# Splitting a decoder layer over eight cores: two arms' row counts, and the width of the first stage's short projections

**Trace summary.** The page is one execution under the profiler, slowest core; times in us unless marked ns, Lnnn a source line. Parts: engine busy times, 40 slices in busy tenths (PEclk is TensorE's granted clock), DMA queues, the critical chain, the costliest instruction groups (busy, mean ns, idle before and its releaser), DMA issues. The chain is left out here.

```text
span 947.4 us, 15772 instructions; the slowest of 8 cores (872.0 to 947.4 us)
## 1 busy us (share of the span) xinstructions
PE 845.4 (89%) x5916; PEld 740.5 (78%) x5916; DVE 553.4 (58%) x943; ACT 445.8 (47%) x838; POOL 275.1 (29%) x415
## 2 busy tenths in 40 slices
PE   1899989998899997699999898959999999999992
PEld 1898988987787753587877576439899999999992
DVE  2644458979959432335555646624468888873322
ACT  3746774645644641332233333246565555554321
POOL 3340442544661321015433424400222222220001
PEclk9858999999899995799999999559999999999996
DMA  6555544253263410412030000018324454545411
GB/s 203 178 68 139 109 105 125 73 147 78 71 148 77 85 45 0 158 45 89 1 109 1 1 1 1 1 61 307 90 70 154 147 152 148 155 143 161 133 34 57
DMA packets 74970, 91.61 MB, mean 97 GB/s; under 512 B 25289, under 2 KB 59593, under 8 KB 74879
## 3 DMA queue, kind: packets, MB, share of 16 engines
q1 hardware_dynamic: 74879, 90.45, 33.9%
HBM read 76.53 MB, written 13.89 MB: 95 GB/s over the span
## 5 line engine op out<-in xcount | busy, mean ns | idle before, releaser
L2481 PE MATMUL df_b_acc<-df_u_hi,df_w_hi 128*128 128x320 f32 x416 | 130.3, 313 | 0.0
L2481 PE MATMUL df_b_acc<-df_u_hi,df_w_lo 128*128 128x320 f32 x416 | 128.5, 309 | 0.0
L2481 PE MATMUL df_b_acc<-df_u_lo,df_w_hi 128*128 128x320 f32 x416 | 128.5, 309 | 0.0
L1504 PE MATMUL dg_ring<-dx_u,dg_kept 128*128 128x388 f32 (+6 forms) x640 | 117.6, 338 | 0.0
L1504 PEld LDWEIGHTS dg_ring<-dx_u,dg_kept 128*128 128x128 f32 (+1 forms) x640 | 101.7, 185 | 5.9 <-issue 1.1
L1504 PE MATMUL dg_ring<-dx_u,dg_left 128*128 128x388 f32 (+2 forms) x480 | 88.6, 355 | 3.3 <-DVE dg_left L1320 2.0
L1504 PEld LDWEIGHTS dg_ring<-dx_u,dg_left 128*128 128x128 f32 x480 | 85.6, 233 | 4.4 <-issue 2.2
L1946 POOL TENSOR_TENSOR ds_a_row<-ds_a_row,ds_c_row 128x512 f32<-128x512 f32 (+3 forms) x48 | 57.9, 1206 | 99.0 <-DVE ds_c_row L2041 99.0
L2481 PEld LDWEIGHTS df_b_acc<-df_u_lo,df_w_hi 128*128 128x128 f32 x416 | 78.1, 188 | 0.6
L2481 PEld LDWEIGHTS df_b_acc<-df_u_hi,df_w_hi 128*128 128x128 f32 x416 | 78.1, 188 | 0.6
L2481 PEld LDWEIGHTS df_b_acc<-df_u_hi,df_w_lo 128*128 128x128 f32 x416 | 78.1, 188 | 0.0
(11 more groups left out here) (271 smaller groups left out, 1825.6 us busy)
## 6 DMA issues: line engine op xcount, KB each, us to landing
dx_raw<-w_units SPq DMA_DIRECT2D x34, 512.0 KB, 3.9
df_w_more<-w_units SPq DMA_DIRECT2D x34, 512.0 KB, 3.9
dx_raw<-w_in SPq DMA_DIRECT2D x12, 512.0 KB, 4.3
dg_region<-dproj SPq DMA_DIRECT2D x18, 256.0 KB, 4.7
dg_region<-w_in SPq DMA_DIRECT2D x8, 512.0 KB, 6.7
dx_raw<-w_sb SPq DMA_DIRECT2D x8, 512.0 KB, 4.2
dx_raw<-h SPq DMA_DIRECT2D x6, 512.0 KB, 6.1
du_d<-dx_u SPq DMA_DIRECT2D x6, 512.0 KB, 6.2
```

Of the source, the lines that this page charges most:

```text
L1504: last = nc.tensor.matmul(to, weights(tile, wt)[:, k, 0:m], u[:, p, b % 2, k, cols], start=(j == 0), stop=(j == len(parts) - 1))
L2481: last = nc.tensor.matmul(result(r)[:, 0:n], w[:, s, k], right(k, v), start=(first and i == 0), stop=(final and i == len(parts) - 1))
```

**Timings so far.**

- device time, median of 3 runs: 949.58 us (945.26 to 959.85)
- the profiled execution: 951.39 us, span of its slowest core 947.4 us
- spans of cores 0 to 7: 872.0, 947.4, 925.8, 924.4, 874.9, 893.5, 923.7, 928.8 us
- granted clock of cores 0 to 7: 0.944, 0.922, 0.964, 0.921, 0.944, 0.959, 0.921, 0.918
- slowest core (core 1, arm d), busy: PE 845.4 us (89%), PE weight load 740.5, DVE 553.4, ACT 445.8, POOL 275.1
- chain that ended last on it: PE 31%, of it L2481 (products of the third stage) 28%

**Task.**

```python
D_MODEL = 1024; SEQ = 2048; N_META = 16; D_FF = 2816
GDN_HEADS = 4; GDN_DK = 128; GDN_CHUNK = 64; SB_HEADS = 8; SB_DH = 64

def reference(x, meta_tokens, ...):
    h = jnp.concatenate([meta, x], axis=1)
    u = rmsnorm(h, attn_pre_norm[l])
    q_g, k_g, v_g, a_g, b_g, z_g, q_s, k_s, v_s = jnp.split(u @ w_in[l], split_idx, axis=-1)
    y_g = gated_deltanet(q_g, k_g, v_g, a_g, b_g, z_g, ...)   # causal conv, a state carried over chunks of 64, gate silu(z)
    y_s = stick_breaking(q_s, k_s, v_s, sb_norm_w[l])          # strictly causal attention with products of (1 - sigmoid)
    mix = jnp.concatenate([y_g, y_s], axis=-1) @ w_out[l]
    h = h + rmsnorm(mix, attn_post_norm[l])
    f = conv_glu_ffn(rmsnorm(h, ffn_pre_norm[l]), w_ffn_up[l], ffn_conv_w[l], ffn_conv_b[l], w_ffn_down[l])  # 3 taps
    h = h + rmsnorm(f, ffn_post_norm[l])
    return h[:, N_META:]
```

**Modification.** The arms get a width `made`, their `w` rounded up to 64, and the first stage uses it where it used `qw`; the queries that it stores in DRAM are that wide. The second stage still works on `qw` columns: where `made` is smaller it fills the first columns with zeros. Arm d gets 302 rows of its own and arm b 242. So `made` is 320 in arm d, where `qw` was and is 384; in every other arm `made` equals `qw`. The width `w` of arm d goes from 320 to 304 and that of arm b from 228 to 244. Arms d and c begin their blocks with 16 rows fewer (1190 and 1444 rows in all, from 1206 and 1460), and arm b ends at the same row as before. The ranks of arms d and c are other ones.

```diff
--- before.py
+++ after.py
@@ -49,6 +49,7 @@
         self.q_tiles = -(-self.w // P)
         self.by_rows = by_rows
         self.qw = self.q_tiles * P
+        self.made = -(-self.w // 64) * 64
         self.single = len(blocks) == 1
         self.head = self.rows % P
         self.nt = self.rows // P + 1
@@ -67,9 +68,9 @@
 ARMS = [
     Arm("f", [490], False, [(0, 4)], [(0, 4)], [(0, 4)]),
     Arm("e", [382], False, [(0, 2), (2, 4), (4, 7)], [(0, 3), (3, 7)], [(4, 7), (2, 4), (0, 2)]),
-    Arm("d", [318], False, [(0, 2), (2, 4), (4, 7), (7, 10)], [(0, 3), (3, 7), (7, 10)], [(7, 10), (4, 7), (2, 4), (0, 2)]),
+    Arm("d", [302], False, [(0, 2), (2, 4), (4, 7), (7, 10)], [(0, 3), (3, 7), (7, 10)], [(7, 10), (4, 7), (2, 4), (0, 2)]),
     Arm("c", [254], False, [(0, 3), (3, 6), (6, 9), (9, 12)], [(0, 3), (3, 8), (8, 12)], [(9, 12), (6, 9), (3, 6), (0, 3)]),
-    Arm("b", [226], False, [(0, 3), (3, 6), (6, 9), (9, 11), (11, 14)], [(0, 3), (3, 9), (9, 14)],
+    Arm("b", [242], False, [(0, 3), (3, 6), (6, 9), (9, 11), (11, 14)], [(0, 3), (3, 9), (9, 14)],
         [(11, 14), (9, 11), (6, 9), (3, 6), (0, 3)]),
     Arm("a", [126, 126, 126], True, [(0, 3), (3, 6), (6, 9), (9, 11), (11, 14), (14, 17)], [(0, 3), (3, 9), (9, 14), (14, 17)],
         [(14, 17), (11, 14), (8, 11), (5, 8), (2, 5), (0, 2)]),
@@ -121,7 +122,7 @@
 
 
 
-    NT, ROWS, W, QW, HEAD, tile_rows = arm.nt, arm.rows, arm.w, arm.qw, arm.head, arm.tile_rows
+    NT, ROWS, W, QW, HEAD, tile_rows = arm.nt, arm.rows, arm.w, arm.made, arm.head, arm.tile_rows
     NC = NT
     PADDED = NC * P
     ZERO = PADDED - ROWS
@@ -238,16 +239,16 @@
                   "ACT": "P T3 FO SIL T4 O X1 T2 SILQ A3 X2 T5 XS T1 F1 WS A2",
                   "POOL": "ZF ZO TRO ZC C2 F1 QN1 QN2 FO O X1 A2 TR WS XS SE",
                   "SP": "LB FL SPILL XL WL C SO MS SI LC LX ST C2"},
-            "d": {"PE": "T2 FO OT O T1 A1 T4 KS QN2 SP T5 A3 X2 V F1 T3 P",
-                  "DVE": "OT F1 P A1 KS SP D X2 H QN2 A2 FO TO XS U WS V A3",
-                  "ACT": "T5 P T2 X2 XS F1 WS SIL O X1 A2 A3 FO T3 SILQ T1 T4",
-                  "POOL": "QN2 A2 SE XS ZO TR F1 TRO ZC C2 X1 WS FO QN1 O ZF",
-                  "SP": "FL SO LC SI XL C ST MS LB LX WL C2 SPILL"},
-            "c": {"PE": "T3 T2 T1 T4 F1 V A1 SP O T5 OT KS A3 X2 FO QN2 P",
-                  "DVE": "A2 QN2 H TO OT XS V D A3 P KS A1 X2 U F1 SP FO WS",
-                  "ACT": "T5 F1 WS T1 X2 XS P SIL X1 A3 T3 A2 O T4 SILQ FO T2",
-                  "POOL": "A2 O QN1 QN2 ZF FO TR SE WS X1 ZO XS TRO F1 C2 ZC",
-                  "SP": "MS XL C2 ST C SPILL SO FL LB LX SI LC WL"},
+            "d": {"PE": "KS OT V A3 T5 SP O F1 A1 T1 T3 QN2 T2 T4 X2 FO P",
+                  "DVE": "WS U A3 KS A1 FO X2 XS P F1 QN2 TO D V H SP A2 OT",
+                  "ACT": "A2 T3 T5 P XS T1 X2 T4 A3 F1 SIL WS X1 T2 FO SILQ O",
+                  "POOL": "SE C2 X1 WS TR ZO QN2 QN1 ZF O XS FO F1 ZC TRO A2",
+                  "SP": "MS C2 SO LB FL SI LC WL SPILL XL ST LX C"},
+            "c": {"PE": "A3 O T5 V T1 SP OT T4 QN2 T3 KS FO X2 A1 F1 T2 P",
+                  "DVE": "A2 P X2 D H F1 XS SP TO V U OT A1 WS QN2 FO A3 KS",
+                  "ACT": "T5 O A3 P X2 X1 SILQ T4 XS FO A2 F1 SIL T1 T3 T2 WS",
+                  "POOL": "QN1 F1 TRO XS SE A2 ZF X1 WS FO ZO TR ZC QN2 C2 O",
+                  "SP": "XL SO LB LX WL LC FL C2 MS ST SPILL SI C"},
             "b": {"PE": "T4 X2 T3 T1 O KS A3 SP A1 T5 F1 V T2 QN2 OT P FO",
                   "DVE": "H V P D FO TO QN2 KS SP A3 X2 A1 XS U OT WS F1 A2",
                   "ACT": "O T5 F1 P X2 SILQ X1 SIL FO T2 T1 WS T3 A2 XS A3 T4",
@@ -1891,7 +1892,7 @@
 
             for n in range(2, 4):
                 load_w(n)
-            sp.dma_start(q_raw[:], proj_q[8:12].rearrange("t p k -> p t k")).then_inc(q_in, 16)
+            sp.dma_start(q_raw[:, :, QW - arm.made:], proj_q[8:12].rearrange("t p k -> p t k")).then_inc(q_in, 16)
             sp.dma_start(ident[:], ident_d).then_inc(ident_in, 16)
             for tile, dram in consts:
                 sp.dma_start(tile[:], dram).then_inc(const_in, 16)
@@ -1916,6 +1917,8 @@
         @block.gpsimd
         def _(pool):
             nc.gpsimd.memset(zeros[:], 0.0).then_inc(zero_ok, 1)
+            if arm.made < QW:
+                nc.gpsimd.memset(q_raw[:, :, 0:QW - arm.made], 0.0).then_inc(zero_ok, 1)
             nc.gpsimd.memset(carry[:], 1.0).then_inc(mem_ok, 1)
             nc.gpsimd.memset(eps[:], EPS).then_inc(mem_ok, 1)
             nc.gpsimd.memset(floor[:], 0.0).then_inc(mem_ok, 1)
@@ -1992,6 +1995,8 @@
             for n in range(5):
                 hi(n)
             act.wait_ge(q_in, 16)
+            if arm.made < QW:
+                act.wait_ge(zero_ok, 2)
             nc.scalar.copy(q_hi[:], q_raw[:]).then_inc(qh_ok, 1)
             for kind, n in EVENTS:
                 if kind == "proj":
@@ -2925,7 +2930,7 @@
     def layer(arm):
         proj = nc.dram_tensor(arm.tag + "proj", (2 * GH, P, arm.rows), F32).ap()
         u_d = nc.dram_tensor(arm.tag + "u_d", (2, P, KT, arm.rows), F32).ap()
-        proj_q = nc.dram_tensor(arm.tag + "proj_q", (12, P, arm.qw), F32).ap()
+        proj_q = nc.dram_tensor(arm.tag + "proj_q", (12, P, arm.made), F32).ap()
         m_blocks, inverse, inverse_t = (nc.dram_tensor(arm.tag + n, (arm.nt, GH, 4, 32, 32), F32).ap()
                                         for n in ("m_blocks", "inverse", "inverse_t"))
         y_t = nc.dram_tensor(arm.tag + "y_t", (KT, P, arm.w), F32).ap()
```

**Effect.** The kernel now needs 1.6% less time.

The changed kernel takes 934.16 us (median of 4 runs, 930.45 to 938.32), the kernel before beside it 950.07 us. The ratio is 0.9843, with a 95% interval of 0.9803 to 0.9883: 1.6% faster, and inside the forecast range of 931 to 947 us. It lies 5 us under the forecast middle of 939 us.

A forecast was written before the change was run, and what follows sets the result against it. TensorE was taken to bound the third stage of arms d and b, with arm b becoming slowest: 925.8 + 10.7 = 936.5 us, plus 2.5 us to the device time, about 939 us; 8 times in 10 between 931 and 947 us.

The forecast's parts named there:

- Which core ends last: Across cores after the change: arm b slowest at 936.5 us, ahead of arm a at 928.8 and arm d near 927.
- The price of 16 columns in arm d's third stage: Third stage of arm d: 1776 matmuls, 16 columns fewer at 0.38 ns each, save 10.7 us or less.
- The price of 16 columns in arm b: Third stage of arm b: 16 columns more on 1776 matmuls at 0.38 ns each cost 10.7 us or more.
- The base of arm b: Core 2 before the change: its span taken as 925.8 us, to which 10.7 us were added.
- The first stage of arm d: Core 1: 288 narrower matmuls save 7.0 us, a section and rows fewer 3 us; new ranks 5 us either way.
- The strongest way to a slower kernel: Arm b's granted clock drops from 0.964 to 0.94, adding some 23 us, for a time of 962 us.

**Why the forecast of the time was right, and which of its steps were not.**

**The main cause.** Before the change core 1 (arm d) ended last in all 25 runs that are compared here. In the series of 18 among them its median was 945.0 us, with core 2 (arm b) at 930.5 and the cores of arm a at 924 to 925 us behind it. The change moves 16 rows from arm d to arm b. That costs arm b 4.0 us of its third stage and saves arm d 13.9 us of its own. The move alone, with the first stage's width and ranks of before, made the kernel 1.1% faster (ratio 0.9889, interval 0.9819 to 0.996), 940.8 us. The width alone did nothing that can be measured (0.9986, 0.9961 to 1.0011), and width and ranks without the rows made it slower (1.0101, 1.0017 to 1.0185). All three together take core 1 to 911 to 915 us in three runs of four, far under the others, and the metric stops at the next cores: core 2 at 928 to 934 us and core 7 up to 931 us, plus 2 to 4 us from the slowest span to the device time. That is the measured 934.16 us, ratio 0.9843 (0.9803 to 0.9883). Its interval overlaps that of the rows alone: what width and ranks add to the device time is not shown beyond the noise, while on core 1 they take the median from 938.7 to 913.6 us.

**Which core ends last** was foreseen by the medians: arm b becomes the slowest, with arm a just behind (929.3 and up to 925.5 us), and whatever arm d saves beyond that is lost to the metric. Core 1 saved 31 us, the device time fell by 16. Single runs differ: core 2 ended last in two of four, core 7 in one, and in one core 1 still did, at 931.4 us.

**The price of 16 columns in arm d's third stage** was put at 10.7 us (1776 matmuls, 0.38 ns for each column). It was more: 66 matmuls in a row went from 9.72 to 9.24 us, 7.3 ns each, which is 12.9 us over 1776, and the whole stage went from 303.4 to 289.5 us, 13.9 us. The profiles of all seven kernels agree: 289.4 to 290.5 us in the four with 302 rows, 303.2 to 303.6 us in the three with 318.

**The price of 16 columns in arm b** was the step that failed and that the time hung on. The forecast gave it the same 0.38 ns for each column, 10.7 us or more, from a straight line between the 111 ns of 228 columns and the 146 ns of 320. Measured: from 7.36 to 7.51 us for 66 matmuls, 2.3 ns each, 4.0 us in all. Over all runs core 2 has a mean of 930.9 us with 226 own rows (39 runs) and 933.2 us with 242 (22 runs). The line isn't straight. The other arms of the kernel before show its upper part (start, duration, what; arms c, e and f, with 254, 382 and 490 columns):

```profile
859.93 7.86 PE cf_b_acc L2481 x66
...
831.33 11.59 PE ef_b_acc L2481 x66
...
821.52 14.67 PE ff_b_acc L2481 x66
```

That is 119.1, 175.6 and 222.3 ns, and with arm d's 147.1 ns at 318 columns some 0.44 ns for each column; drawn down, it meets 111.5 ns at an estimated 237 columns. Below that the matmul costs the same whatever its columns: with arm b's products cut to 128 columns and arm d's to 226, both took 112 ns. Arm b at 226 columns stood on that floor, and of its 16 new columns only the last five or so had to be paid. The floor goes with loading the weight block: at half clock, with 64 moving columns in both, it was 213 ns for a block of 128 columns and 107 ns for one of 64. The Trainium skill, TensorE: Matmul & The Clock Gate, section LDWEIGHTS (loading the stationary operand), has the load time as the block's column count over 1.2 in ns, whatever the rows; that would be an estimated 107 ns for 128 columns. The trace agrees in part: the floor was 111.5 ns at full clock, and it halved with the block, but at half clock the same 128 columns took 213 ns, twice the page's figure. For this kernel the measured values decide.

**The base of arm b** was read from one profile, 925.8 us. Over 18 runs of the kernel before, the core has a median of 930.5 us, between 925.0 and 935.4. The forecast therefore began 5 us too low and then added 7 us too much; the two errors nearly cancel, which is luck: with both put right the sum for the core would have been 934.5 us, 2 us under the forecast's. The forecast's 936.5 us for the core stood beside 928.4 to 934.1 measured.

**The first stage of arm d** was put at 10 us of saving, 7.0 for the narrower products and 3 for a section and rows that fall away, with 5 us either way for the ranks, so that core 1 would end at 927 us. It ended at a median of 913.6 us, and with the rows and the width changed the ranks alone were worth 18.8 us (932.4 to 913.6). That model failed, and it didn't matter to the metric because core 2 ended later anyway. The table takes the medians of core 1, and adds back the 13.9 us of third stage where the rows were changed. The store of y is the transfer that ends the first stage. What is left is an estimate of the change of the first stage, as the second took 266 to 269 us in all seven profiles.

| kernel | core 1, median us (runs) | left for the first stage | store of y and granted clock up to it, profiled run |
|---|---|---|---|
| before | 945.0 (18) | | 378.1, 0.90 |
| width alone | 943.0 (10) | -2.0 | 376.1, 0.89 |
| rows alone | 938.7 (4) | -6.3 + 13.9 = +7.6 | 390.3, 0.88 |
| rows and width, ranks of before | 932.4 (10) | -12.6 + 13.9 = +1.3 | 385.9, 0.86 |
| rows and new ranks, width of before | 931.7 (4) | -13.3 + 13.9 = +0.6 | 390.1, 0.91 |
| width and new ranks, rows of before | 957.7 (4) | +12.7 | 384.3, 0.90 |
| all three | 913.6 (4) | -31.4 + 13.9 = -17.5 | 359.7, 0.94 |

(The profiled run was the slowest or nearly the slowest on core 1 in the three kernels with changed rows and a store at 385.9 us or later, so those stores are on the late side. The rows alone and the pair of width and new ranks ran beside seven runs of before with a median of 946.5 us; against these the two are 1.5 us lower.) Of the parts and pairs that were run none shortens the stage by more than 2 us; all three together shorten it by 17.5 us, 18.4 in the profile. The new ranks by themselves were not run on arm d. Less work in the stage is not less time: what an order of the work gives depends on the row counts and the width it is used with.

Arm c, whose width is the same in all kernels, shows this with both of its parts apart and together. The medians of core 5, where arm c runs:

| arm c | ranks of before | new ranks |
|---|---|---|
| rows of before | 895.0 us (18 runs) | 905.4 us (4) |
| 16 rows fewer | 922.0 us (10) | 889.5 us (4) |

Either part alone makes it slower, by 27 and by 8 to 10 us (895.0 and, in the series beside the 905.4, 897.1 before). Both together make it 5.5 us faster, and 2.0 us in the four runs of the kernel with arm d's old width (893.0).

How the order makes the difference is only partly shown. Up to the store, TensorE in the profiles, line by line (window, busy us and matmuls, granted clock, DMA share, GB/s), before:

```profile
0.00:378.10 378.10, 328.73 (x2598) 0.90 0.41 103
```

after:

```profile
0.00:359.70 359.70, 296.51 (x2546) 0.94 0.40 107
```

with the rows and the width changed and the ranks of before:

```profile
0.00:385.90 385.90, 329.22 (x2582) 0.86 0.41 100
```

The last two do the same work in another order (their counts differ by records that a trace lacks), though the last was one of the slowest of ten runs. Multiplied by the granted clock the windows are 359.7 x 0.94 = 338 and 385.9 x 0.86 = 332 us, and before 378.1 x 0.90 = 340 us: what the new order gains against either shows as a higher clock, not as less waiting, for TensorE is idle for 63.2 us of the stage after the change, 56.7 us with the ranks of before and 49.4 us in the kernel before. This holds for these three alone: with the new ranks and only one of the two sizes the same product is 346 us (width) and 355 us (rows), and TensorE is idle for 71.5 and 66.0 us. One place where the clocks part is early in the stage. Before, TensorE runs at the lower level here:

```profile
40.00:50.00 10.00, 8.00 (x41) 0.57 0.70 125
50.00:60.00 10.00, 10.00 (x49) 0.50 0.09 12
60.00:70.00 10.00, 10.00 (x49) 0.50 0.79 125
```

After the change it makes some 85 matmuls in 10 us there, not 49, and the clock falls only in the window from 70 to 80 us, of whose first half TensorE was busy for 0.66 us:

```profile
50.00:60.00 10.00, 9.48 (x83) 1.00 0.70 104
60.00:70.00 10.00, 10.00 (x87) 1.00 0.71 160
70.00:80.00 10.00, 4.84 (x25) 0.68 0.70 179
```

A clock of 0.50 is the 1.2 GHz level, 1.00 the 2.4 GHz one. But this stretch doesn't settle the matter. The kernel with the new width and ranks on the old row counts kept 1.00 from 40 to 70 us and its stage still ended at 384.3 us. Its end of the stage:

```profile
300.00:384.30 84.30, 63.90 (x544) 0.76 0.15 38
```

against that of the changed kernel:

```profile
300.00:359.70 59.70, 53.82 (x528) 0.89 0.18 48
```

There TensorE does as many matmuls in 25 us more, waits longer and has the lower clock. Which comes first, the waits or the clock, stays open; no run fixed one of them and changed the other.

**The strongest way to a slower kernel** was put at a granted clock of arm b that falls from 0.964 to 0.94, 962 us. It did not come: core 2 kept 0.961 to 0.970 after the change.

**What to carry to other kernels.**

When the slowest of several cores gets less to do, price the gain only down to the next cores, and read their spans from many runs, not from one profile: here one read 5 us low. Before pricing columns, find where the matmul leaves the floor of its weight load. In this kernel, with a new weight block for each matmul, columns were free up to an estimated 237 and cost 0.44 ns each above it, so rows are best moved onto cores that stand on the floor. And after a change of sizes, try other orders of the work before judging the sizes: here the same 16 rows fewer made arm c 27 us slower with its old order and 2 to 5.5 us faster with another.

**What the runs showed of the hardware that was not expected.**

With the third stage's products cut to 64 moving columns instead of 254, arm c was not faster but slower: it ran them at a granted clock of 0.50, 213 ns each, and its core took 1056.8 us where the full products took 893.5 us. Arm b, cut to 128 columns, stayed at 1.00 and 112 ns, and its core took 933.1 us. TensorE was busy without a gap in the long stretches of both. Why the clock was lower in arm c is not shown.

The end of core 1 fell in two groups in several kernels, with the program unchanged: 911 to 915 and 931.4 us (clock 0.938 to 0.947 against 0.924) in the changed kernel, 930 to 933 and 945.3 us (0.941 to 0.943 against 0.924) with the rows and the ranks alone changed.
